# Moving steps between engines' queues, and a narrower last inversion level, in a two-block transformer kernel

### What does this kernel compute?

```python
def first_block(x, ...):
    x = x + 0.5 * swiglu_ffn(rms_norm(x, ffn1_norm[l]), ffn1_w13[l], ffn1_w2[l])
    h = rms_norm(x, mix_norm[l])
    a, g, q, k, v, fl = jnp.split(h @ w_in[l], splits, axis=-1)
    y_conv = conv_module(a, g, conv_w[l], conv_b[l], conv_ln_g[l], conv_ln_b[l])
    y_attn = forgetting_attention(q, k, v, fl + forget_b[l])
    y = jnp.concatenate([rms_norm(y_conv, out_norm_conv[l]), rms_norm(y_attn, out_norm_attn[l])], axis=-1)
    x = x + y @ w_out[l]
    x = x + 0.5 * swiglu_ffn(rms_norm(x, ffn2_norm[l]), ffn2_w13[l], ffn2_w2[l])
    return rms_norm(x, final_norm)

def gated_delta_rule(q, k, v, g, beta):          # chunks of 64 tokens
    G = jnp.cumsum(g, axis=-1)
    ...
    a_low = jnp.where(strict, beta[..., None] * kk * decay_mat, 0.0)
    rhs = jnp.concatenate([v * beta[..., None], k * (beta * jnp.exp(G))[..., None]], axis=-1)
    sol = lax.linalg.triangular_solve(a_low + eye, rhs, left_side=True, lower=True, unit_diagonal=True)
    ...

def second_block(x, p, ...):
    for i in range(2):
        hn = rms_norm_2(h, ln_mix[i])
        h = h + (gdn_mixer(hn, ...) if i == 0 else sb_mixer(hn, k_sh, v_sh, ...))
        h = h + swiglu(rms_norm_2(h, ln_ffn[i]), ffn_w_in[i], ffn_w_out[i])
        h = h + (p[i] @ ple_w_proj[i]) * jax.nn.sigmoid(rms_norm_2(h, ln_ple[i]) @ ple_w_gate[i])
        if i == 0:
            k_sh, v_sh = shared_kv(h, kv_norm, w_kv, k_norm)
    return h
```

### What does the change do?

Seven places are changed. ScalarE takes two exponentials of the decay vectors ahead of the two copies of `knat`. The sixth inversion level is computed on half the rows and columns: the first product reads 64 rows and 64 columns, ScalarE copies the lower 64 partitions alone, without the mask `lower`, and the second product reads 64 rows. In the first mixer VectorE takes a convolution tap at head 2 and one fewer behind the last head, and the layer norm's gain step moves ahead of the low part of the attention half. The two splits behind the inversion move ahead of its last subtractions. The head sums of the queries in the third mixer move behind a split. And the transposes at the end of the first mixer's output product (`middle`) stand before its last rows rather than halfway through them.

```diff
@@ -639,13 +639,13 @@
...
                         act.activation(lkq[:], lkq[:], ACT.Copy, scale=-0.5).then_inc(did("g_lkq"), 1)
+                        act.wait_ge(*once("g_vec"))
+                        act.activation(vec[:, CKS:CQS + 1, :, :], vec[:, ROWA:ROWQ + 1, :, :], ACT.Exp)
+                        act.activation(vec[:, CVN:BETA + 1, :, :], vec[:, CVN:BETA + 1, :, :], ACT.Exp).then_inc(did("g_vexp"), 1)
                         for g in range(HG):
...
                                 .then_inc(sem("g_knat"), 1)
-                        act.wait_ge(*once("g_vec"))
-                        act.activation(vec[:, CKS:CQS + 1, :, :], vec[:, ROWA:ROWQ + 1, :, :], ACT.Exp)
-                        act.activation(vec[:, CVN:BETA + 1, :, :], vec[:, CVN:BETA + 1, :, :], ACT.Exp).then_inc(did("g_vexp"), 1)
                     act.wait_ge(w_used, s + 2 * b + 2)
@@ -695,8 +695,7 @@
...
                     act.wait_ge(sem("i_Y"), UNITS * 5 + q + 1)
-                    act.activation(Y[q].rearrange("p (h c) -> p h c", h=4), bank[q][:].rearrange("p (h c) -> p h c", h=4)[:, :, 0:64],
-                                   ACT.Copy, scale=lower[:]).then_inc(sem("i_Y6"), 1)
+                    act.activation(Y[q][64:], bank[q][64:, 0:256], ACT.Copy).then_inc(sem("i_Y6"), 1)
 
@@ -950,7 +949,6 @@
...
                 pool.memset(maskT[:], 0.0)
-                pool.memset(lower[:], 1.0)
                 pool.memset(pair[:], 0.0)
@@ -958,7 +956,6 @@
...
                 select(maskT[:], ALU.is_ge, -BIG, 0, [[1, P]], -1)
-                select(lower[:], ALU.is_ge, 0.0, -64, [[0, 1]], 1)
                 views = [lvl[:, l - 1, :].rearrange("p (i j) -> p i j", j=2 ** l) for l in range(1, 6)]
@@ -1164,13 +1161,14 @@
...
                     dve.tensor_reduce(nmx[:, h, 1:2], bank[6 + h % 2][:, P:384], AX_X, ALU.max, negate=True).then_inc(sem("at_nm"), 1)
-                    if h not in (0, 2):
-                        convolve(1)
+                    if h == 0:
+                        continue
+                    convolve(1)
                     if h in (2, 5):
...
                 step(dve.reciprocal(rinv[:], rsum[:]))
-                convolve(2)
+                convolve(1)
                 dve.wait_ge(sem("at_pv"), H1)
@@ -1186,11 +1184,11 @@
...
                     dve.wait_ge(sem("c_nm"), t + 1)
+                    dve.scalar_tensor_tensor(out=aff[:, t, :], in0=y_nat[:, t, :], scalar=c_nmean[:, t:t + 1], in1=ln_row[:, LNG, :],
+                                             op0=ALU.add, op1=ALU.mult).then_inc(sem("c_gain"), 1)
                     dve.wait_ge(sem("a_hi"), t + 1)
...
                                       xThi[:, CT:KD, t * P:(t + 1) * P].bitcast(F32), ALU.subtract).then_inc(sem("a_lo"), 1)
-                    dve.scalar_tensor_tensor(out=aff[:, t, :], in0=y_nat[:, t, :], scalar=c_nmean[:, t:t + 1], in1=ln_row[:, LNG, :],
-                                             op0=ALU.add, op1=ALU.mult).then_inc(sem("c_gain"), 1)
                 for t in range(NT):
@@ -1335,6 +1333,7 @@
...
                             ins.then_inc(sem("i_U"), 1)
+                split(s + 14 + SPLIT)
                 for q in range(UNITS):
@@ -1347,7 +1346,6 @@
...
                 gate_gain(1)
-                split(s + 13 + SPLIT)
                 dve.wait_ge(sem("g_sg"), 4)
@@ -1377,7 +1375,6 @@
...
                        .then_inc(sem("r_o1"), 1)
-                split(s + 14 + SPLIT)
                 gated(1, lambda h: o2[:, 1, h * P:(h + 1) * P])
@@ -1441,10 +1438,9 @@
...
                 head_norm(0, 1)
-                split(s + 5 + SPLIT)
-                head_sums(1, 0)
                 split(s + 6 + SPLIT)
                 dve.wait_ge(*once("s_qg"))
+                head_sums(1, 0)
                 head_norm(1, 0)
@@ -1538,14 +1534,12 @@
...
 
-            def rows(w, t, src, k0, nk, psums, begins, ends, only=None, by_bank=None, between=None):
+            def rows(w, t, src, k0, nk, psums, begins, ends, only=None, by_bank=None):
 
...
                 for n, (k, c) in enumerate(order):
-                    if between and n == nk:
-                        between()
                     if t == 0 and k == nk // 2 and w in HALVED:
@@ -1584,12 +1578,11 @@
...
                         k_ready(t)
-                    last = (i, t) == (n - 1, NT - 1)
-                    if last and middle and not pairs:
+                    if (i, t) == (n - 1, NT - 1) and middle:
                         middle()
...
                     ins = rows(s + i, t, src, k0, 2, [out_bank(t, 0), out_bank(t, 1)], i == 0, i == n - 1,
-                               by_bank=sem("wide_half") if i == n - 1 else None, between=middle if last and pairs else None)
+                               by_bank=sem("wide_half") if i == n - 1 else None)
                     if t == NT - 1:
@@ -1938,10 +1931,12 @@
...
                     b, n = 2 ** l, UNITS * (l - 1)
+                    k = slice(0, P if l < 6 else 64)
                     for q in range(UNITS):
...
                         for h in range(4):
-                            ins = pe.matmul(bank[q][:, h * P:(h + 1) * P], A_[q][:, h, :], T[q][:, h, :], start=True, stop=True)
+                            c = slice(0, P if l < 6 else 64)
+                            ins = pe.matmul(bank[q][:, h * c.stop:(h + 1) * c.stop], A_[q][k, h, :], T[q][k, h, c], start=True, stop=True)
                         ins.then_inc(sem("i_Y"), 1)
@@ -1954,7 +1949,7 @@
...
                             else:
-                                ins = pe.matmul(bank[q][0:64, c], Y[q][:, c], U[q][:, h, 64:], start=True, stop=True)
+                                ins = pe.matmul(bank[q][0:64, c], Y[q][64:, c], U[q][64:, h, 64:], start=True, stop=True)
                         ins.then_inc(sem("i_Z"), 1)
```

More of the change, by code:

```diff
@@ L211, in build_program @@
         (qkT, sg, knat, bv, dg, dec, AT, QKT, pair, maskT, gident_r, gmask_r, S, v_or_TU, y4, sq4, u4, lvl, vec,
-         zab, eab, gl, lkq, oss, oms, ors, lower) = region(
+         zab, eab, gl, lkq, oss, oms, ors) = region(
             [("qkT", [P, 2 * H2, SEQ], F32), ("sg", [P, NT, D], F32), ("knat", [P, H2, P], F32), ("bv", [P, NT, D], F32),
@@ L220, in build_program @@
              ("lkq", [P, NT, 2 * H2], F32), ("oss", [P, NT, H2], F32), ("oms", [P, NT, H2], F32),
-             ("ors", [P, NT, H2], F32), ("lower", [P, 1], F32)])
+             ("ors", [P, NT, H2], F32)])
         abT = dg[0:4 * H2, 0:2, :].rearrange("p a b -> p (a b)")
```

### What did one profiled run look like?

One profiled execution on the slowest core, in us unless ns is written; L12 is line 12 of the kernel. 1 busy time (PEld: TensorE's weight loads), 2 busy tenths in 40 slices (PEclk: granted clock), 3 DMA queues, 4 the chain that ended last, 5 costly groups with the idle time before them and its releaser, 6 DMA issues.

```text
span 1265.0 us, 16501 instructions
## 1 busy us (share of the span) xinstructions
PE 1252.4 (99%) x6711; PEld 1074.4 (85%) x6711; DVE 759.2 (60%) x891; ACT 621.0 (49%) x798; POOL 74.6 (6%) x127
## 2 busy tenths in 40 slices
PE   8999999999999999999999999999999999999998
PEld 6888888998888888899999888888888888888887
DVE  4654536897655545687677655554678546545445
ACT  5544336665544443655623544443466845444433
POOL 1000002002000000300001000000024000000000
PEclk9999999999999999999999999999999999999999
DMA  8866464452666564554202476645366417665530
GB/s 272 281 185 195 172 215 149 166 176 61 192 193 179 193 214 142 180 165 164 87 1 67 129 240 193 196 171 196 141 216 207 141 58 235 191 198 185 196 137 34
DMA packets 140427, 212.27 MB, mean 168 GB/s; under 512 B 10265, under 2 KB 101277, under 8 KB 140348
## 3 DMA queue, kind: packets, MB, share of 16 engines
q1 hardware_dynamic: 140352, 211.22, 51.2%
HBM read 210.14 MB, written 1.05 MB: 167 GB/s over the span
## 4 chain that ended last, share of the span: by engine, by line
PE 93%; DVE 3%; ACT 2%; POOL 1%; DMA 0%; issue 0%; SPq 0%; ACTq 0%; DVEq 0%; POOLq 0%
PE bank L1534 27%; PE bank L1536 27%; PE bank L1535 27%; PE bank L1944 2%; PE bank L1676 2%; PE bank L1955 1%; PE bank L1565 1%; DVE y L1132 1%; DVE wlo L1024 1%; PE bank L1917 1%; PE bank L1910 1%; PE bank L1871 1%; PE bank L1963 1%; DMA raw<-in_ffn_w_dram 0%; ACT whi L393 0%
## 5 line engine op out<-in xcount | busy, mean ns | idle before, releaser
L1024 DVE TENSOR_TENSOR wlo<-raw,whi 128x2048 fp32r<-128x2048 f32 (+1 forms) x190 | 416.6, 2196 | 286.2 <-ACT whi L393 286.2
L393 ACT ACTIVATE whi<-raw 128x2048 fp32r<-128x2048 f32 x190 | 362.9, 1914 | 233.8 <-PE bank L1536 224.9
L1534 PE MATMUL bank<-whi,xThi 128*128 128x512 f32 x1024 | 406.1, 397 | 2.5 <-DVE xTlo L1047 1.0
L1536 PE MATMUL bank<-whi,xTlo 128*128 128x512 f32 x1024 | 400.6, 391 | 0.0
L1535 PE MATMUL bank<-wlo,xThi 128*128 128x512 f32 x1024 | 400.1, 391 | 0.0
L1534 PEld LDWEIGHTS bank<-whi,xThi 128*128 128x128 f32 x1024 | 193.1, 189 | 42.7 <-issue 1.5
L1536 PEld LDWEIGHTS bank<-whi,xTlo 128*128 128x128 f32 x1024 | 193.0, 188 | 41.1
L1535 PEld LDWEIGHTS bank<-wlo,xThi 128*128 128x128 f32 x1024 | 193.3, 189 | 38.4
L1534 PE MATMUL bank<-whi,hThi 128*128 128x512 f32 x352 | 138.1, 392 | 0.0
L1536 PE MATMUL bank<-whi,hTlo 128*128 128x512 f32 x352 | 137.1, 390 | 0.0
L1535 PE MATMUL bank<-wlo,hThi 128*128 128x512 f32 x352 | 137.0, 389 | 0.0
(11 more groups left out here) (396 smaller groups left out, 1188.9 us busy)
## 6 DMA issues: line engine op xcount, KB each, us to landing
raw<-in_ffn_w_dram SPq DMA_DIRECT2D x176, 256.0 KB, 4.1
raw<-in_ffn_w_in_dram SPq DMA_DIRECT2D x176, 256.0 KB, 3.9
raw<-in_ffn_w_dram SPq DMA_DIRECT2D x22, 1024.0 KB, 4.9
raw<-in_ffn_w_out_dram SPq DMA_DIRECT2D x22, 1024.0 KB, 4.9
raw<-in_gdn_w_in_dram SPq DMA_DIRECT2D x16, 1024.0 KB, 5.3
raw<-in_w_in_dram SPq DMA_DIRECT2D x10, 1024.0 KB, 5.1
raw<-in_ple_w_gate_dram SPq DMA_DIRECT2D x8, 1024.0 KB, 4.9
raw<-in_w_kv_dram SPq DMA_DIRECT2D x8, 1024.0 KB, 5.9
```

Of the source, the lines that this page charges most:

```text
L393: act.activation(whi[w % SPLIT][:], raw[w % RAW][:], ACT.Copy).then_inc(w_hi, 1)
L1024: dve.tensor_tensor(wlo[w % SPLIT][:, c], raw[w % RAW][:, c], whi[w % SPLIT][:, c].bitcast(F32), ALU.subtract).then_inc(w_lo, 1)
L1534: pe.matmul(psum, lhs[0], rhs[0], start=start, stop=False, skip_group_check=True)
L1536: return pe.matmul(psum, lhs[1], rhs[0], start=False, stop=stop, skip_group_check=True)
```

### How long did it take before?

| | |
|---|---|
| time, median of 3 runs | 1266.77 us (1265.11 to 1267.46) |
| time of the profiled execution | 1266.77 us, span 1265.0 us |
| TensorE matmul busy | 1252.4 us, 99% of the span |
| TensorE weight load busy | 1074.4 us, 85% |
| VectorE busy | 759.2 us, 60% |
| ScalarE busy | 621.0 us, 49% |
| GpSimd busy | 74.6 us, 6% |
| granted TensorE clock | 0.997 |
| chain that ended last | TensorE 93%, VectorE 3%, ScalarE 2%, GpSimd 1% |
| VectorE's split of one slot (L1024), mean of one | 2196 ns |
| longest wait of TensorE in the trace | 2.2 us, at the start |
| A_ by T, 16 matmuls of 128 columns (L1944), on the chain at the sixth level | 3.63 us |
| U by Y, 16 matmuls of 64 columns (L1955), on the chain at the fifth level | 3.52 us |

### What did the forecast say?

The prediction took TensorE to bound the kernel and summed 1.5 + 1.0 + 0.9 + 0.8 - 0.1 = 4.1 us of added time, giving 1270.8 us, range 1268.6 to 1273.2.

### What happened to the run time?

The kernel now needs 0.68% more time.

The changed kernel takes 1274.25 us (median of 4 runs, 1272.28 to 1274.64), against 1265.94 us of the kernel before in the same comparison (1263.66 to 1267.46). It is slower by 8.3 us; the ratio is 1.0068, with a 95% interval of 1.0057 to 1.0081. The forecast had the direction, but 1274.25 us lies outside its range.

What follows compares the result with a forecast made beforehand.

Steps and rivals of the forecast that it cites:

- TensorE bounds the kernel, so new waits are what counts: Whole kernel: TensorE is busy 99% of the span, so only its own work shortened or new waits there change the time.
- The narrow sixth level shortens TensorE's work by 0.1 us: Sixth inversion level: matmuls read 64 columns instead of 128 at the same pace, so only 0.1 us is gained.
- VectorE's two weight splits ahead of the inversion's last subtractions cost 1.5 us: End of inversion: two 2.2 us splits delay the sixth-level subtractions to near 673.3, TensorE wanting them at 671.8; 1.5 us lost.
- The transposes ahead of the last rows of the output product cost 1.0 us: First mixer's output product: TensorE arrives at 315.2, scaled input halves are ready at 315.94 and 316.65; about 1.0 us lost.
- ScalarE's copies of k behind a table load and two exponentials 0.9 us: Copies of k: they end some 1.7 us later, near 602.4, TensorE wanting them at 601.5; 0.9 us lost.
- Smaller waits: Subtraction before the output product's attention half follows a 0.74 us affine step; queries' head sums follow a split; together 0.8 us.
- The rival, about 1264 us: VectorE's reordering clears waits counted as slack and the sixth level runs in half its time; about 1264 us, faster given 0.05.

### Why was the prediction wrong?

The measured outcome, 8.3 us slower (1265.94 to 1274.25 us), has two causes of different kind. New waits of TensorE outside the inversion cost 5.3 us: so much slower, 1270.49 against 1265.15 us, was the kernel with all of the change but the narrow level and the moved splits. And the narrow sixth level of the inversion let TensorE's clock fall to half: with that level narrowed and nothing else changed the kernel took 1268.31 against 1265.15 us, 3.2 us more, with the granted clock at 0.50 from 668 to 672 us, where it was 1.00 before. What makes the clock fall there is not shown beyond this: the kernels with half the rows alone and half the columns alone kept it in their traces.

- *TensorE bounds the kernel, so new waits are what counts.* Right for the waits: it is busy for 99% of both spans, and each wait put into it moved everything behind it. But TensorE's own pace counted as well (next step).
- *The narrow sixth level shortens TensorE's work by 0.1 us, as the pace of its matmuls is the same for 64 and 128 columns.* This step failed. At full clock the pace was indeed the same: with halved columns alone the kernel took 1265.29 us against 1265.11. But on half the rows and half the columns the granted clock fell to 0.50 for some 6.9 us in the changed kernel, and matmuls that took 2.05 us before took 3.13. In its trace this costs 3.1 us, where 0.1 us of gain was written down. The forecast had no term for a lower clock.
- *VectorE's two weight splits ahead of the inversion's last subtractions cost 1.5 us.* Right alone, wrong in the sum. With only the splits moved, TensorE waited 1.44 us and started 1.5 us later, and the kernel took 1266.79 against 1265.15 us. In the changed kernel's trace the slowed products last until the splits are over, and no such wait is left.
- *The transposes ahead of the last rows of the output product cost 1.0 us, and ScalarE's copies of k behind a table load and two exponentials 0.9 us.* Right, a little small: 1.1 us each by how much later the same matmuls start.
- *Smaller waits, a gain step ahead of the attention's low part and the queries' head sums behind a split, cost 0.8 us together.* This step failed too. The low part cost 0.2 us, but the head sums 1.7 us: VectorE now stands idle for 2.73 us ahead of the split and makes the sums behind it. And the convolution tap moved between the attention heads had no term at all. Standing ahead of a split on VectorE, it delayed a maximum, an exponential and a copy in turn, until TensorE waited 1.25 us; the heads start 1.6 us later by it. Together this is some 3.5 us, 2.7 us more than the 0.8 us written down.
- *The rival, about 1264 us: the reordering clears waits on VectorE, and the sixth level runs in half its time.* Neither happened: the reordering added 5.3 us of waits, half the columns alone gained nothing (1265.29 against 1265.11 us), and with both halved the clock did not stay full.

The sum with the terms measured in the traces is 1.8 + 1.1 + 1.1 + 3.1 + 1.7 = 8.8 us, beside 8.3 us between the medians.

The page "TensorE: Matmul & The Clock Gate" of the Trainium skill, under "What's actually happening", says that the clock is gated by how busy TensorE has lately been, with 1.2 and 2.4 GHz as its two levels. The traces agree on the levels (0.50 and 1.00 granted), and they show a fall while the busy column reads 4.00 of 4.00 us: with the narrow level alone the window from 668 to 672 us has a clock of 0.50.

What stays open: in other executions of the changed kernel the mean clock was 0.993 to 0.997 and the time 1272.3 to 1276.8 us; where the clock fell in those is not shown, since only the execution at 1272.45 us left a trace.

### What carries over to other kernels?

A product cut down to half its rows and columns is not free. Where its weight loads take as long as before, as here, there is little to gain at full clock, and a run of such small matmuls can cost the clock for those behind it (3.1 us here), so look at the granted clock of the windows behind it and not at the busy share alone. Where TensorE is the bound, follow each moved step on VectorE through all queues that hang on it up to the next matmul; a 1.7 us step ahead of a maximum came back as a wait of TensorE, two engines later. And costs at one place need not add: a wait of 1.5 us vanished where a slower stretch took its place.

### What did the runs show of the hardware that was not expected?

Half the rows do not shorten a weight load. Here are eight loads of 128 rows before, and of 64 rows after, from the timelines:

```profile
666.88 0.97 PEld L1944 LDWEIGHTS bank<-core_hi,AT 128*128 128x128 f32 x8
```

```profile
667.94 0.97 PEld L1939 LDWEIGHTS bank<-core_hi,AT 64*128 64x128 f32 x8
```

Both take 0.97 us. The page "TensorE: Matmul & The Clock Gate" of the Trainium skill, under "Step-by-step: what each phase is for", says that the time of a load goes by its columns and that the rows do not matter; the traces agree.

The kernel before does not run at full clock throughout either: stretches at half clock near 50 and 514 us, 1.6 us lost in each, are there in some executions and not in others, and set its times apart in steps (1263.5, 1265.1 and 1266.7 us, with mean clocks of about 1.000, 0.999 and 0.997). Three of the other kernels' traces show one between 546 and 552 us. What brings them is not shown. A difference of a single pair of runs below 3 us, two such stretches, says nothing about a change.
